# Which expert weights lie outside the ring: pieces 8 and 9 in place of pieces 0 and 1

## What was changed

The two places in EA are filled at the same point, with pieces 8 and 9 (expert 1, s = 2 and 3). Pieces 0 to 7 fill the ring first, and from piece 10 on every piece has the slot that it had. The two places have semaphores that tell of their use. Because they are in use until expert 1, the scratch of the activations moves: glu and sig to A1, lin and actT into one tile, where the product is written over lin. The slots are first filled in the same order.

```diff
-        def piece_slot(j, s):
-
-            return (PIECES * j + s - AHEAD) % SLOTS
+        def place(g, j, s):
+
+            m = PIECES * j + s
+            return m if isinstance(g, int) and GROUP * PIECES * g + m < SLOTS else m - AHEAD
+
+        def piece_slot(g, j, s):
+
+            return place(g, j, s) % SLOTS
 
         def piece_no(g, j, s):
 
-            return TURNS * g + (PIECES * j + s - AHEAD) // SLOTS
+            return TURNS * g + place(g, j, s) // SLOTS
 
         def is_ahead(g, j, s):
 
-            return isinstance(g, int) and PIECES * (GROUP * g + j) + s < AHEAD
+            return isinstance(g, int) and 0 <= PIECES * (GROUP * g + j) + s - SLOTS < AHEAD
...
         def piece_used(ins, g, j, s):
-            if not is_ahead(g, j, s):
-                ins.then_inc(S(f"slot_used{piece_slot(j, s)}"), 1)
+            if is_ahead(g, j, s):
+                ins.then_inc(S(f"ahead_used{PIECES * j + s - SLOTS}"), 1)
+            else:
+                ins.then_inc(S(f"slot_used{piece_slot(g, j, s)}"), 1)
...
-        glu, sig = EA[:, 4, 0:W], EA[:, 4, W:2 * W]
-        lin, actT = EA[:, 5, 0:W], EA[:, 5, W:2 * W]
+        glu, sig = A1[:, 1, 0:W], A1[:, 1, W:2 * W]
+        lin = actT = choice
...
                     for s in range(AHEAD):
                         act.dma_start(ahead[s].rearrange("p (k n) -> p k n", k=2 // RUN1),
-                                      A["exp_w1"][0, 0:1, 2 * P * s:2 * P * (s + 1), :].rearrange("o (k p j) n -> p (o k) (j n)", p=P, j=RUN1)
+                                      A["exp_w1"][0, 1:2, 2 * P * (s + 2):2 * P * (s + 3), :].rearrange("o (k p j) n -> p (o k) (j n)", p=P, j=RUN1)
                                       ).then_inc(S(f"ahead_landed{s}"), 16)
...
-            for i in (4, 5, 0, 1, 2, 7, 3, 6):
-                if i == 7:
+            for m in (4, 5, 0, 1, 2, 7, 3, 6):
+                if m == 7:
                     filled(sp, "b1")
-                if i == 3:
+                if m == 3:
                     filled(sp, "wo", NT - 1, 1)
-                load_m(AHEAD + i)
+                load_m(m)
             for m in range(SLOTS + AHEAD, GROUP * PIECES):
                 load_m(m)
```

More of the change, by code:

```diff
@@ L321, in build @@
         ahead = [EA[:, 4:8, :].rearrange("p a b -> p (a b)"), EA[:, 0:4, :].rearrange("p a b -> p (a b)")]
-        def piece_slot(j, s):
-            return (PIECES * j + s - AHEAD) % SLOTS
+        def place(g, j, s):
[3 more added lines that the diff above has]
+            return place(g, j, s) % SLOTS
         def piece_no(g, j, s):
-            return TURNS * g + (PIECES * j + s - AHEAD) // SLOTS
+            return TURNS * g + place(g, j, s) // SLOTS
         def is_ahead(g, j, s):
-            return isinstance(g, int) and PIECES * (GROUP * g + j) + s < AHEAD
+            return isinstance(g, int) and 0 <= PIECES * (GROUP * g + j) + s - SLOTS < AHEAD
         def piece(eng, g, j, s):
             if is_ahead(g, j, s):
-                eng.wait_ge(S(f"ahead_landed{s}"), 16)
-                return ahead[s]
-            i = piece_slot(j, s)
+                n = PIECES * j + s - SLOTS
+                eng.wait_ge(S(f"ahead_landed{n}"), 16)
+                return ahead[n]
+            i = piece_slot(g, j, s)
             eng.wait_ge(S(f"slot_landed{i}"), 16 * piece_no(g, j, s) + 16)
@@ L344, in piece_used @@
         def piece_used(ins, g, j, s):
-            if not is_ahead(g, j, s):
-                ins.then_inc(S(f"slot_used{piece_slot(j, s)}"), 1)
+            if is_ahead(g, j, s):
+                ins.then_inc(S(f"ahead_used{PIECES * j + s - SLOTS}"), 1)
+            else:
+                ins.then_inc(S(f"slot_used{piece_slot(g, j, s)}"), 1)
         def products(eng, g, j, s):
-            reached(eng, f"slot_used{piece_slot(j, s)}", piece_no(g, j, s) + 1)
+            if is_ahead(g, j, s):
+                eng.wait_ge(S(f"ahead_used{PIECES * j + s - SLOTS}"), 1)
+            else:
+                reached(eng, f"slot_used{piece_slot(g, j, s)}", piece_no(g, j, s) + 1)
         family = {"mT": "hT", "nT": "hT", "kt": "vt", "bt": "vt", "lak": "lab", "lrb": "lab", "lrk": "lab", "lw": "lora",
```

## What the kernel has to compute

```python
xt = h.reshape(n_tok, d)
logits = (xt @ router_w + router_b).astype(jnp.float32)
top_val, top_idx = lax.top_k(logits, TOP_K)
gate = jax.nn.softmax(top_val, axis=-1)
...
u = x_pad[tok] @ w1[e] + b1[e]
glu = jnp.minimum(u[:, :D_FF], SWIGLU_LIMIT)
lin = jnp.clip(u[:, D_FF:], -SWIGLU_LIMIT, SWIGLU_LIMIT)
act = glu * jax.nn.sigmoid(SWIGLU_ALPHA * glu) * (lin + 1.0)
return act @ w2[e] + b2[e]
```

## The kernel as it stood

| | us |
|---|---|
| median of 3 runs | 1426.85 (1426.08 to 1426.96) |
| profiled execution | 1428.4 |
| its span in the profile | 1426.6 |
| TensorE busy | 1304.0 (91%) |
| VectorE / ScalarE busy | 496.7 / 291.9 |
| transfers in the chain that ended last | 30% |

### Profiler output for the unedited kernel

One profiled execution on the slowest core, in us unless ns is written; L12 is line 12 of the kernel. 1 busy time (PEld: TensorE's weight loads), 2 busy tenths in 40 slices (PEclk: granted clock), 3 DMA queues, 4 the chain that ended last, 5 costly groups with the idle time before them and its releaser, 6 DMA issues.

```text
span 1426.6 us, 20322 instructions
## 1 busy us (share of the span) xinstructions
PE 1304.0 (91%) x8281; PEld 716.0 (50%) x8281; DVE 496.7 (35%) x899; ACT 291.9 (20%) x604; POOL 69.8 (5%) x114
## 2 busy tenths in 40 slices
PE   5998998989899999999999889989898899988897
PEld 5857987877798543433433333333333333333332
DVE  5565444554743232412322232122321232212322
ACT  5534335433432110100100110001100010001100
POOL 0011123302000000000000000000000000000000
PEclk9999999999999999999999999999999999999999
DMA  9333342313176969999999999999999999999996
GB/s 290 119 109 99 119 146 92 120 60 119 60 288 229 398 239 430 426 429 427 426 429 429 428 428 430 429 427 430 429 428 429 429 428 427 430 429 427 430 428 262
DMA packets 70084, 464.74 MB, mean 326 GB/s; under 512 B 6254, under 2 KB 26440, under 8 KB 45320
## 3 DMA queue, kind: packets, MB, share of 16 engines
q1 hardware_dynamic: 69508, 459.61, 78.9%
q10 hardware_dynamic: 516, 4.28, 0.7%
HBM read 462.83 MB, written 1.05 MB: 325 GB/s over the span
## 4 chain that ended last, share of the span: by engine, by line
PE 56%; DMA 30%; DVE 9%; issue 2%; ACT 1%; POOL 1%; SPq 0%; DVEq 0%; ACTq 0%; POOLq 0%
PE bank L899 17%; DMA ring<-in_exp_w 15%; DMA PY<-in_exp_w 14%; PE bank L922 10%; PE bank L579 4%; PE bank L767 3%; PE bank L479 3%; PE bank L480 3%; PE bank L481 3%; PE bank L494 2%; PE bank L496 2%; PE bank L495 2%; PE bank L777 2%; DVE EA L1388 2%; PE bank L869 1%
## 5 line engine op out<-in xcount | busy, mean ns | idle before, releaser
L899 PE MATMUL bank<-ring,merged 128*64 128x512 f32 x1536 | 341.8, 594 | 34.0 <-DMA ring<-in_exp_w 34.0
L1364 DVE TENSOR_TENSOR x<-x,bank 128x512 f32<-128x512 f32 x128 | 81.9, 680 | 665.2 <-PE bank L869 665.2
L899 PEld LDWEIGHTS bank<-ring,merged 128*64 128x64 f32 x1536 | 110.3, 137 | 260.3 <-issue 211.8
L922 PE MATMUL bank<-ring,EA 128*64 128x512 f32 x768 | 170.1, 595 | 23.3 <-DVE EA L1402 23.3
L1455 ACT ACTIVATE A<-bank 128x512 f32<-128x512 f32 x90 | 52.4, 598 | 471.2 <-PE bank L899 448.9
L975 DVE TENSOR_TENSOR w_lo<-ring,w_hi 128x1024 fp32r<-128x1024 f32 x78 | 97.2, 1253 | 96.5 <-ACT w_hi L1455 96.5
L922 PEld LDWEIGHTS bank<-ring,EA 128*64 128x64 f32 x768 | 53.5, 137 | 138.6 <-issue 108.6
L1455 ACT ACTIVATE w_hi<-ring 128x1024 fp32r<-128x1024 f32 x78 | 82.0, 1060 | 112.6 <-PE bank L496 69.0
L479 PE MATMUL bank<-h_hi,w_hi 128*128 128x256 f32 x304 | 90.4, 297 | 1.7 <-DVE h_lo L1045 1.6
L1455 ACT ACTIVATE const<-bank 128x512 f32<-128x512 f32 (+1 forms) x65 | 31.7, 488 | 292.7 <-PE bank L922 244.2
L480 PE MATMUL bank<-h_lo,w_hi 128*128 128x256 f32 x304 | 86.2, 284 | 0.0
(11 more groups left out here) (264 smaller groups left out, 1376.3 us busy)
## 6 DMA issues: line engine op xcount, KB each, us to landing
ring<-in_exp_w SPq DMA_DIRECT2D x144, 2048.0 KB, 31.9
PY<-in_exp_w SPq DMA_DIRECT2D x23, 2048.0 KB, 31.9
A<-in_exp_w SPq DMA_DIRECT2D x23, 2048.0 KB, 30.4
ring<-in_w_in SPq DMA_DIRECT2D x39, 1024.0 KB, 5.3
ring<-in_w_branch SPq DMA_DIRECT2D x6, 1024.0 KB, 5.1
ring<-in_w_mem_kv SPq DMA_DIRECT2D x4, 1024.0 KB, 5.1
EA<-in_exp_w ACTq DMA_DIRECT2D x2, 2048.0 KB, 12.3
A<-in_w_out SPq DMA_DIRECT2D x1, 2048.0 KB, 8.0
```

The lines of the kernel that those rows point to most:

```text
L899: ins = mm(bank[hs, :], xgT[:, j // 2, kc, j % 2 * CAP:(j % 2 + 1) * CAP], w[:, row * 2 * D + c * W:row * 2 * D + (c + 1) * W], start=(kc ...
L922: ins = mm(YB[hs, :], actT[:, (2 * c + s) * CAP:(2 * c + s + 1) * CAP], w[:, c * D + half * W:c * D + (half + 1) * W], start=(s + c == 0), ...
```

## Measured

The edit hardly moved the run time (-0.23%).

The changed kernel takes 1424.22 us (median of 8 runs, 1420.44 to 1425.77) against 1427.2 us for the kernel before in the same comparison (8 runs, 1425.9 to 1428.52). The ratio is 0.9977, with a 95% interval of 0.9967 to 0.9986: faster by 2.0 to 4.7 us.

The account below looks back on a forecast made before the run. The stream of expert weights was taken to bound the kernel late; piece 18 starting at 555.4 instead of 557.7 gave 2.3 us, the moved scratch nothing, and the forecast was 1424.5 us, range 1422.8 to 1426.6.

Parts of the forecast that it names:

- the debt: Pieces 8 and 9 free no slot; piece 18 waits for piece 10's slot, bytes starting at about 555.4 us.
- the stream sets the end: Late in the kernel the end moves one for one with transfers, 4.88 us per 2 MB piece at 430 GB/s.
- Early refills: At expert 0, the slots of pieces 0 and 1 are refilled 7.1 us sooner, at about 506 and 510.
- The net of 2.3 us: Start of piece 18 moves from 557.7 to 555.4: 2.3 us gained of the 9.8 us early refills seem to promise.
- where the old stream became unbroken: Before the change, bytes flow again from 528.4, 1.8 us after issue, then never dry; six pieces, 29.3 us, end at 557.7.
- The time and the chances: Whole kernel 1424.5 us; faster by over 0.2% 0.35, within 0.2% 0.60, slower 0.05.
- The way to the other side: At the first experts, activations lengthen the chain over 1 us or restart takes over 4 us; 1428.5 us; slower 0.05.

Follow-up runs that it names:

- the second: The changed kernel run once more with no edit, against 29 runs of the kernel before: 1424.10 us against 1426.77 us, ratio 0.998.

## Review

### Why the prediction was right, and what was mis-sized

**Main cause, shown.** The kernel's end follows the stream of expert weights, which come in pieces of 2 MB, and counted from the start of expert 0 the change brings the end of that stream forward by 2.7 us. Refills of the eight slots of the ring start 3.6 us after expert 0 begins, where it was 11.0 us, and two more pieces, 2 x 4.9 = 9.8 us, are fetched in time that was idle. Some 7.2 us are given back 40 us later: pieces 8 and 9, which now lie outside the ring, free no slot when they are used. This is the debt: piece 18 must wait for the slot of piece 10. That the return depends on how soon the debt falls due is shown by holding later pieces outside the ring instead. With pieces 14 and 15 the hole shrank to 4.8 us and the kernel took 1421.96 us; with 20 and 21 it shrank to 2.0 us and the kernel took 1420.07 us, beside 1424.10 for the changed kernel and 1426.77 for the kernel before. Each step is one expert later and shrinks the hole by 2.4 and 2.8 us; from the second products of one expert to those of the next it is 549.94 - 523.11 = 26.8 us in the trace of the kernel before, and six pieces cost the stream 6 x 4.9 = 29.4 us, so the stream falls behind by 2.6 us with each expert and the pause costs that much less. With the scratch of the activations moved alone, the kernel took 1426.75 us.

**That the stream sets the end: right.** The chain ends in steps of 34.72 us from issue to landing in both kernels, and the stream moved 428 and 429 GB/s between 700 and 1400 us. The Trainium skill, DMA: Bandwidth & Descriptors, section "Where 436 GB/s comes from", puts the ceiling of the on-chip fabric at 435 GB/s, and the trace agrees: its 428 GB/s lie just below. The same section says that in transfers between HBM, where the weights lie, and the on-chip SBUF the HBM side binds at about 358 GB/s; here, with one core at work, 428 GB/s were measured, and the measurement decides. With the same bytes at the same rate, what a change in the order of the pieces can win is idle time at the head of the stream.

**Early refills, 7.1 us sooner: right in kind, 7.4 us in size.** 11.0 less 3.6 us after the start of expert 0. Between the slots of pieces 0 and 2 lie products of 7.02 us and the step of 0.37 us behind them (504.44 in the chain). The difference does not enter the forecast, since the start of piece 18 hangs on the use of piece 10. When the slot of piece 4 came free, four refills had been issued, against two before.

**The debt, a second hole that ends when the bytes of piece 18 flow, at 555.4 on the time line of the kernel before: right.** In the changed kernel the issue of piece 18 came at 548.36. By 555, 5 x (49 + 370) = 2095 KB had been moved, 4.9 us of full stream, so it flowed as if from 550.1, 1.7 us after the issue, where 1.8 was assumed. Moved by the 5.28 us by which expert 0 was earlier, that is 555.4 on the time line of before.

**The net of 2.3 us: the term that was too small is where the old stream became unbroken.** The forecast took the start of piece 18 in the kernel before, 557.7, less that in the changed one. For the kernel before I let bytes flow without a break from 528.4, by counting all 690 KB of the stretch 525 to 530 as the new transfer. But 4100 KB had been moved by 525 of the 4194 KB of the two pieces before, so 94 KB were their tail and 596 KB are left, 1.4 us: the start was 528.6. And a transfer at the lasting 428 GB/s takes 4.90 us and not 4.88. So piece 18 began at 528.6 + 29.4 = 558.0 before, and the gain is 558.0 - 555.4 = 2.6 us. Measured from the start of expert 0 to the end it is 2.7 and 2.8 us in two traces, and between the medians it is 3.0 us in the first comparison and 2.7 us in the second.

**The time and the chances.** 1424.5 was forecast, and the medians were 1424.22 and 1424.10. I gave the largest chance, 0.60, to a change within 0.2%; the first comparison came out at 0.23% and the second at 0.2%. The line of 0.2% is 2.9 us; the sum of 2.3 us lies on the near side of it, and so does the mended 2.6 us. Both intervals hold the line, so the runs don't say on which side the kernel lies.

**The way to the other side, a time of 1428.5 us by a slower chain of activations or a restart of the stream that takes over 4 us: did not happen.** With the scratch moved alone, the time was 0.9999 of before, and from expert 0 to the end the trace was 0.2 us shorter. In the changed kernel the first and the second products of expert 0 lie 517.84 - 511.83 = 6.0 us apart, as before (523.11 - 517.11), and the restart took 1.7 us from the issue.

### What to carry to other kernels

When a stream of transfers sets the end, count its empty microseconds, not the place where the refills start: an earlier refill is worth only what no later hole takes back. A buffer outside the ring is a loan of slots, due one turn of the ring after its use; let it hold pieces that are needed late, when the stream is the slower side and a backlog of waiting refills covers the pause. Here moving the loan from piece 8 to piece 20 kept 6.7 us in place of 2.7, with the same bytes and the same memory. A piece later than 21 was not tried.

### What the runs showed of the hardware that was not expected

The part ahead of the experts varies by more than the change is worth, in the same program. Expert 0 began at 497.43 us in one execution of the changed kernel and at 501.10 us in another; between 300 and 350 us the granted clock of TensorE was 1.00 in the first and 0.93 in the second, and 0.90 in the kernel before, where expert 0 began at 502.71 us. This stretch (columns as above) in the first trace of the changed kernel, and then in that of the kernel before:

```profile
300.00:350.00 50.00, 43.92 (x539) 37.57 (x540) 26.62 (x54) 19.25 (x62) 7.39 (x16) 1.00 0.25 85
```

```profile
300.00:350.00 50.00, 44.15 (x527) 38.84 (x526) 24.64 (x50) 16.02 (x45) 5.30 (x12) 0.90 0.22 65
```

A clock of 0.90 over 50 us is 10 us at the lower level of 1.2 GHz, by estimate 5 us of work lost: it can account for most of the 5.28 us between these two traces. The sync engine's queue agrees: an issue at 257.05 in the kernel before came at 257.59 in the changed one, and the issue at 348.47 came at 344.77, so 4.2 us of the distance arose between the two. Another 1.0 us arose between 491 and the start of expert 0, where the kernel before had a clock of 0.68 from 495 to 500 and the changed one 1.00. Within the 50 us, from 330 to 335, TensorE was busy for about as long in both, 2.27 us in the changed kernel and 2.36 us in the kernel before; from 335 to 340 the clock was then 1.00 in the one and 0.50 in the other. The Trainium skill, TensorE: Matmul & The Clock Gate, section "What's actually happening", says that the gate's window of observation runs freely and does not begin anew with a kernel, so the moment of a change of level differs from run to run; the traces agree in that the clock fell in this part of the work in one execution and not in the other. That the window's moment was the cause is not shown. The consequence is a practical one: the first trace alone, 8.0 us shorter, would have tripled the gain, while spans counted from the start of expert 0 gave 2.7 and 2.8 us.
